# The order of a hybrid attention layer's stages along its stream of weights, drawn anew

## The diff under test

In each round the `ksv` and `ckv` units come before the `gate` units and not after them. The work on the compressed keys (`ckv_fix`, `ckv_out`, `ckv_norm`, `ckv_F`, and with it the rotary key `kpe_*`) is spread over the steps of the local attention and behind it. The steps of the local attention's tiles move by up to 3, the preparation of branch A's queries (`qn_T`, `qabs`) and its scores come later, in smaller distances from each other. Nothing that is computed changes.

```diff
     STREAM += run_of("shift", _m, 4) + run_of("scale", _m, 4)
+    STREAM += [("ksv", 0, _m), ("ckv", 0, _m)]
     if _m:
         STREAM += run_of("gate", _m - 1, 4)
     if _m == ROUNDS - 1:
         STREAM += run_of("gate", _m, 4)
-    STREAM += [("ksv", 0, _m), ("ckv", 0, _m)]
...
-plan(72, "consts")
+plan(80, "consts")
...
+S0_AT = max(_e + 7, last_unit("qs", 0) + 6)
 for _t in range(KB_MLA):
-    plan(_e + 7 + _t, "ckv_fix", _t)
-    plan(_e + 8 + _t, "ckv_out", _t)
-plan(_e + 9, "kpe_f")
-plan(_e + 10, "kpe_add")
-plan(_e + 14, "kpe_rope", dve=1)
-plan(_e + 14, "ckv_rstd", dve=1)
-plan(_e + 17, "kpe_split")
+    plan(_e + 10 + 4 * _t, "ckv_fix", _t)
+    plan(_e + 11 + 4 * _t, "ckv_out", _t)
+plan(_e + 15, "kpe_f")
+plan(_e + 16, "kpe_add")
+plan(S0_AT + 23, "kpe_rope", dve=1)
+plan(S0_AT + 38, "ckv_rstd", dve=1)
+plan(S0_AT + 46, "kpe_split")
 for _t in range(KB_MLA):
-    plan(_e + 15 + _t, "ckv_norm", _t)
+    plan(S0_AT + 40 + _t // 2, "ckv_norm", _t)
...
 for _t in range(SWA_TILES):
-    _s = S0_AT + 9 * (_t // 2) + 3 * (_t % 2)
+    _s = S0_AT + 9 * (_t // 2) + 3 * (_t >= 4) + 2 * (_t % 2)
...
-for _r, _at in enumerate((16, 19, 25, 28)):
+for _r, _at in enumerate((44, 50, 56, 62)):
     plan(S0_AT + _at, "ckv_F", _r, act=1, dve=1)
-_l = max(last_unit("uq", 1) + 3, S0_AT + 34)
+_l = S0_AT + 53
 plan(_l, "qn_T", dve=1)
-for _i, _at in enumerate((3, 7, 9, 11)):
+for _i, _at in enumerate((6, 12, 16, 21)):
     plan(_l + _at, "qabs", _i, act=1, dve=1)
-_l = max(_l + 13, last_unit("uq", 2) + 4)
-plan(_l - 3, "qpe_rope")
-plan(_l, "qpe_T", act=1, dve=1)
-_l += 2
+plan(_l + 3, "qpe_rope")
+plan(_l + 10, "qpe_T", act=1, dve=1)
 for _i in range(PAIRS):
-    _s = _l + 6 * _i
+    _s = _l + 11 + 5 * _i
     plan(_s, "mla_scores", _i, act=2, dve=1)
     plan(_s + 4, "mla_norm", _i)
-    plan(_s + 5, "mla_probs", _i, act=1, dve=-2)
-    plan(_s + 6, "mla_split", _i)
+    plan(_s + 6, "mla_probs", _i, act=1, dve=-3)
+    plan(_s + 7, "mla_split", _i)
 for _t in range(KB_MLA):
-    plan(_s + 1 + _t, "ckv_T", _t, dve=1)
+    plan(_s + 3 + _t, "ckv_T", _t, dve=1)
 for _r in range(RT):
-    plan(_s + 11 + 4 * _r, "mla_values", _r, act=1)
-_s += 11 + 4 * RT
+    plan(_s + 13 + 2 * _r, "mla_values", _r, act=1)
+_s += 13 + 2 * RT
...
-                        held = [x for x in ROT if row_bank(*x) == bank]
-                        pe.wait_ge(col_out, max(ROW_NO[x] + 1 for x in held if x[0] != "ckv"))
-                        pe.wait_ge(row_added, max(x[1] + 1 for x in held if x[0] == "ckv"))
+                        pe.wait_ge(*row_read(*[x for x in ROT if row_bank(*x) == bank][-1]))
```

More of the change, by code:

```diff
@@ L202 @@
     plan(last_unit("uq", _j), "uq_out", _j, act=1, dve=1)
-S0_AT = max(_e + 7, last_unit("qs", 0) + 6)
 for _t in range(SWA_TILES):
-    _s = S0_AT + 9 * (_t // 2) + 3 * (_t % 2)
+    _s = S0_AT + 9 * (_t // 2) + 3 * (_t >= 4) + 2 * (_t % 2)
     if _t % 2 == 0:
@@ L214 @@
         plan(_s + 9, "swa_values", _t // 2, act=1, dve=1)
-for _r, _at in enumerate((16, 19, 25, 28)):
+for _r, _at in enumerate((44, 50, 56, 62)):
     plan(S0_AT + _at, "ckv_F", _r, act=1, dve=1)
-_l = max(last_unit("uq", 1) + 3, S0_AT + 34)
+_l = S0_AT + 53
+assert _l >= last_unit("uq", 1) + 3
 plan(_l, "qn_T", dve=1)
-for _i, _at in enumerate((3, 7, 9, 11)):
+for _i, _at in enumerate((6, 12, 16, 21)):
     plan(_l + _at, "qabs", _i, act=1, dve=1)
-_l = max(_l + 13, last_unit("uq", 2) + 4)
-plan(_l - 3, "qpe_rope")
-plan(_l, "qpe_T", act=1, dve=1)
-_l += 2
+assert _l + 3 >= last_unit("uq", 2) + 2
+plan(_l + 3, "qpe_rope")
+plan(_l + 10, "qpe_T", act=1, dve=1)
 for _i in range(PAIRS):
-    _s = _l + 6 * _i
+    _s = _l + 11 + 5 * _i
     plan(_s, "mla_scores", _i, act=2, dve=1)
     plan(_s + 4, "mla_norm", _i)
-    plan(_s + 5, "mla_probs", _i, act=1, dve=-2)
-    plan(_s + 6, "mla_split", _i)
+    plan(_s + 6, "mla_probs", _i, act=1, dve=-3)
+    plan(_s + 7, "mla_split", _i)
 for _t in range(KB_MLA):
-    plan(_s + 1 + _t, "ckv_T", _t, dve=1)
+    plan(_s + 3 + _t, "ckv_T", _t, dve=1)
 for _r in range(RT):
-    plan(_s + 11 + 4 * _r, "mla_values", _r, act=1)
-_s += 11 + 4 * RT
+    plan(_s + 13 + 2 * _r, "mla_values", _r, act=1)
+_s += 13 + 2 * RT
 for _i in range(PAIRS):
```

## What the kernel has to compute

```python
shift, scale, gate = split(silu(c) @ w_ada + b_ada, 3)        # the same for the context with c_ctx
h = rmsnorm(x, norm_g) * (1 + scale) + shift
z = h @ w_in + b_in
c_q, c_kv, k_pe, gate_a, q_s, k_s, v_s, gate_b, mg_a, mg_b = split(z)
# branch A: multi-head latent attention, 8 heads, over all 768 keys
q = rmsnorm(c_q) @ w_uq;  k_nope, v = rmsnorm(c_kv) @ w_ukv;  rotary on 64 columns of q and on k_pe
a = softmax(q @ [k_nope, k_pe].T * scale) @ v
# branch B: local attention, 16 heads in 4 groups, |i-j| <= 128 and all context keys, a sink logit
b = softmax([q_s @ k_s.T * scale + mask, sink]) @ v_s
y = sigmoid(mg_a) * ((a * silu(gate_a)) @ w_branch_a) + sigmoid(mg_b) * ((b * silu(gate_b)) @ w_branch_b)
out = rmsnorm(x + gate * (y @ w_out), final_g)
```

## Where the time went without the edit

| | before |
|---|---|
| time, median of 3 | 598.18 us (598.16 to 598.28) |
| profiled execution, its time | 598.03 us |
| its span on the slowest core | 596.5 us (the cores: 589.1 to 596.5) |
| PE busy | 506.8 us (85%) |
| DVE busy | 283.5 us (48%) |
| ACT busy | 144.0 us (24%) |
| POOL busy | 21.5 us (4%) |
| moved by DMA | 174.70 MB, 293 GB/s over the span |

### Its profile

How to read it: one execution, slowest core, us unless ns; L and a number is a source line. 1 busy time by engine, 2 the same in 40 slices (tenths; PEclk the granted TensorE clock), 3 DMA queues, 4 the chain that set the end, 5 groups by cost and what they waited for, 6 DMA issues and landing times.

```text
span 596.5 us, 9119 instructions; the slowest of 8 cores (589.1 to 596.5 us)
## 1 busy us (share of the span) xinstructions
PE 506.8 (85%) x3110; PEld 283.1 (47%) x3110; DVE 283.5 (48%) x484; ACT 144.0 (24%) x260; POOL 21.5 (4%) x20
## 2 busy tenths in 40 slices
PE   1679898999999989999768787999999999786662
PEld 0256565666766765545324344456555554222110
DVE  1053436455663666344695656444453307453322
ACT  1232212214141312120466554111341000000101
POOL 0020101011010101000000000000000000000000
PEclk9999798999999999899987999899999999899997
DMA  8999797989999699699678787799999989999992
GB/s 214 333 344 336 248 307 255 310 312 316 342 336 343 235 309 326 216 316 330 223 244 281 260 275 259 261 288 326 332 298 309 303 303 306 302 328 342 346 351 52
DMA packets 25771, 174.70 MB, mean 293 GB/s; under 512 B 3136, under 2 KB 3584, under 8 KB 6016
## 3 DMA queue, kind: packets, MB, share of 16 engines
q1 hardware_dynamic: 24000, 166.65, 83.8%
q10 hardware_dynamic: 1728, 7.47, 4.5%
HBM read 173.59 MB, written 0.52 MB: 292 GB/s over the span
## 4 chain that ended last, share of the span: by engine, by line
PE 62%; DMA 14%; DVE 12%; issue 6%; ACT 4%; SPq 1%; DVEq 0%; ACTq 0%; POOL 0%; POOLq 0%
PE ps L586 16%; DMA raw<-in_stream 14%; PE ps L643 11%; PE ps L632 10%; PE ps L553 7%; PE ps L697 3%; PE ps L708 3%; PE ps L638 2%; PE ps L722 2%; PE ps L802 1%; PE ps L822 1%; DVE small L1097 1%; DVE e_gate L1290 1%; DVE ckv L1212 1%; DVE spT_lo L1315 1%
## 5 line engine op out<-in xcount | busy, mean ns | idle before, releaser
L586 PE MATMUL ps<-raw,own 128*64 128x512 f32 x480 | 119.7, 626 | 2.3 <-DVE row_acc L1169 1.5
L553 PE MATMUL ps<-raw,small 128*2 128x256 f32 x768 | 58.1, 407 | 16.8 <-DMA raw<-in_stream 16.8
L632 PE MATMUL ps<-hi,w 128*128 128x290 f32 x256 | 61.1, 332 | 10.9 <-DVE w L1068 5.2
L643 PE MATMUL ps<-w,hi 128*128 128x512 f32 x192 | 62.7, 407 | 0.8 <-DVE ckv L1212 0.8
L632 PEld LDWEIGHTS ps<-hi,w 128*128 128x128 f32 x256 | 44.8, 208 | 28.0 <-issue 28.0
L586 PEld LDWEIGHTS ps<-raw,own 128*64 128x64 f32 x480 | 31.0, 140 | 53.1 <-issue 50.9
L586 PE MATMUL ps<-raw,m_F 128*64 128x512 f32 x128 | 31.0, 601 | 16.8 <-DMA raw<-in_stream 16.2
L643 PEld LDWEIGHTS ps<-w,hi 128*128 128x128 f32 x192 | 34.2, 188 | 18.8 <-issue 12.5
L1212 DVE TENSOR_TENSOR ckv<-ps,ckv 128x1024 f32<-128x1024 f32 x21 | 25.6, 1220 | 35.5 <-PE ps L643 35.5
L883 ACT COPY ada_rows<-ps 128x256 f32<-128x256 f32 x24 | 8.9, 372 | 137.9 <-PE ps L553 136.4
L632 PE MATMUL ps<-lo,w 128*128 128x290 f32 x128 | 40.5, 316 | 0.0
(11 more groups left out here) (261 smaller groups left out, 700.2 us busy)
## 6 DMA issues: line engine op xcount, KB each, us to landing
raw<-in_stream SPq DMA_DIRECT2D x151, 1024.0 KB, 10.3
x<-in_x SPq DMA_DIRECT2D x8, 772.0 KB, 11.4
w_uk<-in_w_uk ACTq DMA_DIRECT2D x1, 2048.0 KB, 11.4
w_uv<-in_w_uv ACTq DMA_DIRECT2D x1, 2048.0 KB, 14.4
bias_bc<-in_bias_bc ACTq DMA_DIRECT2D x15, 128.0 KB, 7.4
blob<-in_blob SPq DMA_DIRECT2D x1, 640.0 KB, 12.7
kpe_raw<-in_w_kpe SPq DMA_DIRECT2D x1, 512.0 KB, 16.1
x_own<-in_x_own ACTq DMA_DIRECT2D x1, 512.0 KB, 10.3
```

The source lines that it names most:

```text
L553: ins_ = mm(ps[32 * k:32 * k + 2, bank, 0:MC], silu_c[:, 4 * a + k, :], raw[:, u % RAWS, k * MC:k * MC + MC], start=a == 0, stop=a == 3)
L586: ins_ = mm(ps[row:row + OWN, bank, :], tokens[:, k, :], raw[:, u % RAWS, k % 2 * N:k % 2 * N + N], start=k < 2, stop=k >= 2 * UNITS_OF[ki ...
L632: ins_ = mm(ps[:, b + half, 0:HALF], wk[:, w_part, col:col + P], h[x_part][:, rows], start=kk == 0 and n == 0, stop=kk == 1 and n == 2)
L643: ins_ = mm(ps[:, b + t, :], h[x_part][:, rows], wk[:, w_part, kk * N:kk * N + N], start=kk == 0 and n == 0, stop=kk == 1 and n == 2)
```

## Expected

TensorE was taken to bound the kernel behind a full ring, and the weight stream at the end, from 540 to 570 us. The terms 7 + 3 + 3.7 - 1.5 gave about 12 us, so 586 us, range 577 to 595.

## Timing with the edit

The kernel now needs 3.5% less time.

The kernel after takes 577.72 us (577.19 to 578.34, 4 runs), the one before 598.23 us beside it: a ratio of 0.9649 (95% interval 0.9624 to 0.9674), 20.5 us less. The profiled execution of after took 577.19 us, its slowest core 575.7 us. PE busy 500.1 us (before 506.8), DVE 282.9 us (283.5), ACT 142.8 us (144.0): the same instructions with less idle time and a higher clock.

A forecast was written before the change was run, and what follows sets the result against it.

The forecast's parts named there:

- the term that turned out to be the largest: In the rounds, TensorE waits 5.2 us for split weights; with the units four earlier, 3 us were expected back.
- the pile of VectorE's work behind the rounds: From 300 to 345 us, compressed keys' work beside local softmax keeps TensorE waiting; moving it out gives 6 to 8 us.
- branch A's later end: Branch A's last products move six units later; with the ring full, each saves 0.62 us, 3.7 us at the end.
- new waits: Branch A's work, pressed into fewer units, loses some of the gain: 1 to 2 us, taken as 1.5.
- all of TensorE's idle time ahead of the last stretch delays the end one for one: Before the last stretch the ring is full and the DMA queue waits for TensorE, so its idle time delays the end.
- The way to the other side: Branch A becomes a chain of waits, costs TensorE 15 us and more, kernel ends at 602 us; slower: 0.09.

## Review

### Why the prediction was right, and which term it mis-sized

**Faster, and within the range.** Forecast were 586 us and a range of 577 to 595; measured 577.7 us, 0.7 us inside the range's lower edge. The way was right, the gain was 20.5 us and not 12. That it stayed within the range is in part luck, for the term that turned out to be the largest had been put at a quarter of its size.

**The main cause, and the step that failed.** The main cause is that the key and value weights of the rounds (units 0 to 111) are split earlier, so that TensorE no longer waits for VectorE there. The prediction gave 3 us to the rounds, out of 5.2 us in which TensorE waits for split weights. The rounds gave 12.8 us: the first product behind them starts at 267.0 us and not at 279.8 us (median of the cores), and with the new order of the stream alone the median core took 584.2 us and not 596.2, 12.0 us less. The wait that the prediction named was the right one; its size was off, for two reasons that the traces of the slowest cores show.
- The 5.2 us were not all of the waits. VectorE works in order and got behind around the splits; its later sums of TensorE's products (1.6, 1.5 and 0.8 us of waits) cost another 3.9 us. All these waits together fell from 9.1 to 1.1 us.
- A wait of TensorE can be paid twice. From 60 to 66 us TensorE was busy for 3.1 of 6 us, the rest being one wait of 2.9 us; from 66 to 72 us it was busy for 6.00 of 6 us at a granted clock of 0.50, which is 1.2 GHz and not 2.4. From 60 to 90 us the clock was 0.89 and from 90 to 120 us 0.94; after the change it is 1.00 in both, which is 0.11 x 30 + 0.06 x 30 = 5.1 us of full speed. The Trainium skill ("TensorE: Matmul & The Clock Gate", "What's actually happening") names these two levels as the only ones of this gate; the 0.50 of this window agrees.

From 240 to 270 us the clock is 0.94 before and 1.00 after, 1.8 us more. Against that stands a new wait of 1.9 us for the stream. 8.0 + 5.1 + 1.8 - 1.9 = 13.0 us is an estimate out of these rows of the two slowest cores, where the rounds end 14.8 us earlier (282.3 and 267.5 us). Where the other 1.8 us come from stays open. The median core lost less clock before (0.94 in both of the first windows, 0.99 in the last) and has no such wait after: 8.0 + 3.6 + 0.3 = 11.9 us, beside the 12.8 us measured.

Not every wait was paid twice. The 4.0 us for the very first split, with TensorE busy for 2.65 of 6 us from 30 to 36 us, were followed by a clock of 1.00 from 36 to 42 us, before and after. And with the changed steps of the middle alone, core 5 had the same 2.9 us of waiting and no drop behind it:

```profile
60.00:66.00 6.00, 3.13 (x27) 2.30 (x25) 3.03 (x5) 1.66 (x3) 1.58 (x2) 1.00 1.01 330
66.00:72.00 6.00, 6.00 (x65) 4.15 (x68) 2.67 (x6) 0.37 (x1) 0.00 (x0) 1.00 0.74 264
```

No run shows what decides it, and none took the clock's share apart from that of the waits.

**What in the rounds did it.** For the most part not the earlier landing of the weights but the earlier split that it went with. In the old stream, with nothing but the splits planned four steps earlier, the rounds ended 8.7 us earlier. With the new stream and the splits left at the old steps, the kernel took 601.6 us and the whole gain was gone, some of it because unsplit units then block the ring of 12 places into which the stream is loaded. The new stream with its early splits ended the rounds 11.4 us earlier, so 2.7 us of that came only with both.

**The middle: right in sum, not in parts.** Forecast were 6 to 8 us for the pile of VectorE's work behind the rounds, 3.7 us for branch A's later end, less 1.5 us for new waits: 9.2 us. The changed steps without the new stream gave 8.5 us (587.7 and not 596.2 us, median of the cores). The pile's own stretch, up to 339 us, lost 5.9 us of TensorE's waits for VectorE and ACT (14.5 to 8.6), close to the 6 to 8 us. Over a longer stretch the waits for VectorE and ACT behind the rounds fell from 24.4 us (14.5 until 339 us, 7.3 until 390, 2.6 until 510) to 12.7 us, which is 11.7 us and more than was taken. But 7.7 us of waits for the stream took their place between 339 and 390 us. This is where the prediction's step fails that all of TensorE's idle time ahead of the last stretch delays the end one for one: TensorE has caught up with the stream, and loading 2 MB of other weights 21 us earlier changed neither that wait nor the time (577.5 us). What the clock gave back there (0.84 and 0.77 before, 1.00 and 1.00 after from 300 to 330 us) was not separated from the rest.

**The 3.7 us for six units of lateness are not borne out.** The term took the ring as full throughout. With the new stream, branch A's values moved late and its scores left, the median core took 587.0 us and not the 584.2 us of the new stream alone. TensorE first ran out of the stream and then blocked it. In the full change the scores move along, so the term stays open there, neither shown nor refuted.

**The way to the other side did not come.** Branch A with its pairs five units apart was to cost 15 us of new waits; from 390 to 450 us TensorE waits 2.8 us in all for other engines.

### What to carry to other kernels

On an engine that works in order, plan the short piece that feeds TensorE ahead of longer ones that are not yet needed: here a split of 0.75 us was the last of eight pieces, and planning the splits four steps earlier, with nothing else changed, ended the rounds 8.7 us earlier where TensorE's own waits for them were 5.2 us. When a wait of TensorE is priced from a profile, look at the granted clock of the slices behind it, and at the waits that the same late engine causes one stage on. And where TensorE and a ring of transfers are nearly balanced, ask of every gap that closes whether the stream can keep up, and of every late placement what runs in the hole that it leaves.

### What the runs showed of the hardware

- In the kernel before, VectorE's two low-part operations took 1.65 and 1.36 us at 91.96 and 93.53 us, where the same forms right before took 0.75 and 0.48 us. GpSimd had two operations in work in that time:

```profile
91.70 2.91 POOL L534 TENSOR_TENSOR w<-raw,w 128x448 fp32r<-128x448 f32 x2 [29.51 <-ACT w L854]
```

  The same two lengths came back in two other rounds in which GpSimd had operations in work beside them (1.70 and 1.37 us from 145.54 us on, 1.65 and 1.36 us from 171.82 us on), and in no other round. In the kernel after no low-part operation took longer than 0.75 us. So 0.9 us were lost twice, in the very chain that TensorE waited for. The Trainium skill ("SBUF — State Buffer", "SBUF: two separate sides") says that the two engines share one pair of ports, and that an operation of VectorE with two inputs in SBUF and one of GpSimd that reads SBUF keep each other out for a whole instruction; the added 0.9 us fit that in kind, though they are shorter than half of GpSimd's 2.91 us for two operations. No run took the overlap away alone.
- With the splits late, one of each two neighbouring cores was much slower than the other at nearly the same clock: 599.8, 591.3, 596.6, 585.2, 599.1, 588.4, 597.0 and 586.8 us for cores 0 to 7, and in other runs the other core of a pair. Up to 300 us core 0 waited 14.1 us for the stream and its neighbour 10.4 us, core 2 14.5 us and its neighbour 6.5 us. What decides between neighbours was not tested.
